# Where the prompt's expert steps stand among the sample's dense points: an explicit share for each point instead of a share by estimated duration

**Profile.** The page is one execution under the profiler, slowest core; times in us unless marked ns, Lnnn a source line. Parts: engine busy times, 40 slices in busy tenths (PEclk is TensorE's granted clock), DMA queues, the critical chain, the costliest instruction groups (busy, mean ns, idle before and its releaser), DMA issues.

```text
span 4780.6 us, 42013 instructions
## 1 busy us (share of the span) xinstructions
PE 3754.9 (79%) x12514; PEld 2014.8 (42%) x12514; DVE 3277.3 (69%) x7641; ACT 1566.6 (33%) x4574; POOL 1826.6 (38%) x1515
## 2 busy tenths in 40 slices
PE   7887789796797666767867679889599777777776
PEld 4546464446453233324533346445454233322222
DVE  1323698768898976666567768877889866755555
ACT  2321341001343434434333333100234444444444
POOL 2330132243344434454444323234244454444443
PEclk8989899898899888988988899999799899999999
DMA  7665377676899989999999767757699999999998
GB/s 272 209 226 206 145 287 285 251 294 229 339 420 406 386 334 399 417 410 390 385 420 420 283 250 282 297 210 276 254 375 412 407 399 417 410 415 421 422 421 345
DMA packets 231551, 1604.70 MB, mean 336 GB/s; under 512 B 27590, under 2 KB 29938, under 8 KB 42908
## 3 DMA queue, kind: packets, MB, share of 16 engines
q0 software_dynamic: 198016, 1395.87, 73.0%
q1 hardware_dynamic: 33308, 206.16, 11.1%
HBM read 1590.62 MB, written 11.30 MB: 335 GB/s over the span
## 4 chain that ended last, share of the span: by engine, by line
PE 34%; DMA 29%; DVE 24%; issue 6%; ACT 5%; POOL 2%; SPq 0%; ACTq 0%; DVEq 0%; POOLq 0%
DMA sb_arena<-in_peer_uv,sb_idx 15%; PE ps L1149 12%; DMA sb_gbufs<-in_peer_uv,sb_idx 11%; PE ps L1045 6%; DVE sb_gbufs L1965 5%; PE ps L1086 3%; DVE sb_arena L1965 3%; DVE sb_eacc L1988 3%; PE ps L726 2%; PE ps L753 2%; DMA sb_ring<-in_w_oab 1%; DVE sb_arena L1951 1%; ACT sb_small L1435 1%; DVE sb_arena L1953 1%; DVE sb_arena L1948 1%
## 5 line engine op out<-in xcount | busy, mean ns | idle before, releaser
L2208 POOL DMA_INDIRECT sb_gbufs<-in_peer_uv,sb_idx x768 | 1004.9, 1308 | 1741.3 <-DVE sb_eacc L1988 748.9
L1149 PE MATMUL ps<-sb_gbufs,sb_dge 128*128 128x512 f32 x1792 | 899.2, 652 | 288.7 <-ACT sb_dge L1456 285.1
L1149 PE MATMUL ps<-sb_arena,sb_dge 128*128 128x512 f32 x1792 | 875.7, 638 | 261.5 <-ACT sb_dge L1456 261.3
L2208 POOL DMA_INDIRECT sb_arena<-in_peer_uv,sb_idx x512 | 620.7, 1212 | 741.5 <-PE ps L1149 620.4
L1965 DVE CUSTOM_DVE_ANT_0 sb_gbufs<-sb_gbufs,sb_keep 128x1024 f32<-128x1024 f32 x512 | 626.3, 1236 | 371.2 <-DMA sb_gbufs<-in_peer_uv,sb_idx 369.5
L1965 DVE CUSTOM_DVE_ANT_0 sb_arena<-sb_arena,sb_keep 128x1024 f32<-128x1024 f32 x512 | 621.7, 1228 | 329.9 <-DMA sb_arena<-in_peer_uv,sb_idx 327.9
L1149 PEld LDWEIGHTS ps<-sb_gbufs,sb_dge 128*128 128x128 f32 x1792 | 356.9, 208 | 793.0 <-ACT sb_dge L1456 398.0
L1149 PEld LDWEIGHTS ps<-sb_arena,sb_dge 128*128 128x128 f32 x1792 | 349.5, 203 | 755.7 <-ACT sb_dge L1456 382.1
L1432 ACT ACTIVATE sb_small<-sb_small 128x2 f32<-128x2 f32 x512 | 104.1, 203 | 1510.3 <-DVE sb_small L1965 1507.8
L1988 DVE SCALAR_TENSOR_TENSOR sb_eacc<-sb_gbufs,sb_small,sb_eacc 128x1024 f32<-128x1024 f32 x315 | 412.5, 1309 | 7.5
L1439 ACT ACTIVATE sb_small<-sb_small 128x1 f32<-128x1 f32 x1024 | 340.5, 379 | 50.1 <-ACT sb_small L1435 2.2
(11 more groups left out here) (274 smaller groups left out, 4308.1 us busy)
## 6 DMA issues: line engine op xcount, KB each, us to landing
sb_ring<-in_w_wq SPq DMA_DIRECT2D x48, 1024.0 KB
sb_keep<-in_w_ada POOLq DMA_DIRECT2D x52, 512.0 KB, 6.2
sb_ring<-in_w_hy SPq DMA_DIRECT2D x24, 1024.0 KB
sb_ring<-in_w_oab SPq DMA_DIRECT2D x18, 1024.0 KB
sb_ring<-in_w_ga SPq DMA_DIRECT2D x16, 1024.0 KB
sb_ring<-in_w_gb SPq DMA_DIRECT2D x16, 1024.0 KB
sb_ring<-in_w_out SPq DMA_DIRECT2D x14, 1024.0 KB
sb_gbufs<-in_peer_uv,sb_idx POOLq DMA_INDIRECT x768
```

Of the source, the lines that this page charges most:

```text
L1149: q = pe.matmul(ps[:, c, :], dge[:, b, :], gbuf[b][:, D + c * 512:D + c * 512 + 512], start=(h == 0 and i == 0), stop=(h == HALVES - 1 and ...
L2208: nc.gpsimd.indirect_dma_start(out=gbuf[b], out_offset=None, in_=I["peer_uv"], in_offset=bass.IndirectOffsetOnAxis(ap=idx[:, col:col + 1], ...
```

**Timings so far.**

| | before |
|---|---|
| median of 3 runs | 4796.32 us (4787.72 to 4805.21) |
| profiled execution | 4782.38 us, span 4780.6 us |
| TensorE busy | 3754.9 us, 79% |
| VectorE busy | 3277.3 us, 69% |
| ScalarE / GpSimd busy | 1566.6 us, 33% / 1826.6 us, 38% |
| granted TensorE clock, mean | 0.917 |
| DMA | 1604.70 MB, mean 336 GB/s |
| chain that ended last | PE 34%, DMA 29%, DVE 24%, issue 6%, ACT 5% |

**Task.**

```python
def _peer(h, wq, sub_keys, u_tab, v_tab):        # 8 heads, 16 experts each: 128 rows per token
    q = (xt @ wq).reshape(T, P_HEADS, 2, KEY_HALF)
    s = jnp.einsum('thpk,hpnk->thpn', q, sub_keys)
    ...                                           # best 16 experts of each head: idx, g
    u = jnp.take(u_tab, i_i, axis=0)
    a = jax.nn.gelu(jnp.einsum('td,thkd->thk', x_i, u))
    return jnp.einsum('thk,thkd->td', a * g_i, jnp.take(v_tab, i_i, axis=0))

def _layer(x, mod, lp, rope, ctx):
    proj = (_rmsnorm(x, lp['norm_mix']) * (1 + scale1) + shift1) @ lp['w_in']
    cq, ckv, kr, hy_in, gates = jnp.split(proj, cuts, axis=-1)
    attn = _mla_attend(qn, qr, kn, kr_keys, v)
    hy = _hyena(hy_in, ...)                       # y = x2 * conv(x1 * conv(v)), each conv by FFT
    g_a, g_b = jnp.split(jax.nn.sigmoid(gates), 2, axis=-1)
    merged = g_a * (attn @ lp['w_oa']) + g_b * (hy @ lp['w_ob'])
    x = x + gate1 * (merged @ lp['w_out'])
    h2 = _rmsnorm(x, lp['norm_ffn']) * (1 + scale2) + shift2
    return x + gate2 * _peer(h2, ...), ckv, kr
```

**Modification.** The 260 units are laid by a new table of shares, one number for each D point. `spread` no longer takes a fraction of the paces at which to end. Nothing is computed otherwise, and the number of units is the same.

```diff
+    def share(self):
+        front, attention = [1, 6, 6, 6, 6, 2, 6, 6, 6, 6, 7, 8], [2] * (NH * self.nt) + [4]
+        first = [4] * 6 + [1] + [3] * 2 + [1] * 4 + [1] * 4 + [0] * 4 + [0, 2]
+        second = [0] + [2, 0, 0, 0] + [0] * EARLY + [0] * 4
+        end = [12, 3, 4] + [13] * 5 + [0.8] * (4 * self.nt) + [0] + [0] * 34
+        return front + attention + first + second + end
...
-def spread(pace, first, steps, end):
-    order, done, at, whole = [], 0, 0.0, sum(pace[first:]) * end
-    for k, us in enumerate(pace):
+def spread(share, first, steps):
+    order, done, at, whole = [], 0, 0.0, sum(share[first:])
+    for k, part in enumerate(share):
         order.append("D")
         if k >= first:
-            at += us
+            at += part
             while done < steps and (done + 0.5) * whole / steps <= at:
                 order.append("E")
                 done += 1
-    return order + ["E"] * (steps - done)
+    assert done == steps
+    return order
...
         wq = len(pace) - 2 * (NHP + 1)
-        end = sum(pace[:wq]) / sum(pace)
-        order = spread(pace, 0 if layer else 5, UNITS * (PAIRS + 1), end - 0.005)
+        assert len(GR[1].share()) == len(pace)
+        order = spread(GR[1].share(), 0 if layer else 5, UNITS * (PAIRS + 1))
```

**Outcome.** Change in run time: +1.8%.

The changed kernel takes 4878.93 us (4874.73 to 4881.45, 4 runs) beside 4793.64 us for the kernel before (4 runs): 1.0175 times as long, 95% interval 1.016 to 1.0191. The prediction was 4763 us. The profiled execution has a span of 4879.0 us. TensorE is busy 3794.1 us, VectorE 3276.5 us, which is what it was, and the mean granted clock is 0.905.

A forecast was written before the change was run, and what follows sets the result against it. The prediction held that no engine bounds the whole stretch, the limit changing from stage to stage. 36 us saved less 21 given back, taken as 15 to 20 us per layer, some 34 in all, gave 4763 us, range 4728 to 4798.

The forecast's parts named there:

- a front busy 29 of 48 us: Front: 17 more units, 25 us of work on VectorE busy 29 of 48 us, make it about 8 us longer.
- attention's 104 of 113: Attention: 11 more units, 16 us of work on VectorE busy 104 of 113 us, make it about 6 us longer.
- both engines nearly full: Gates: 29 more units, 43 us on VectorE busy 96 of 148 us, nearly fill TensorE and VectorE; 7 us longer.
- the strongest way to the other side: Gates bound by gathers and VectorE together: 15 us more per layer, with a longer front, gives about 4800 us.
- The convolutions: Convolutions lose about 37 units, 55 us of VectorE; only TensorE's idle 28 us can return, 12 taken.
- The outputs: Outputs lose 9 units, about 14 us of VectorE; TensorE's end comes 15 to 20 us sooner.
- The first queries: First queries lose 11 units and get 8 to 12 us shorter.
- The gain side: Savings in outputs, first queries and convolutions together: 36 us per layer.
- 36 us saved less 21 given back: Per layer: outputs, first queries and convolutions save; front, attention and gates give back; net 15 to 20 us.

**Why the prediction was wrong.**

**The place of the loss.** The main cause of the 85 us is the expert units that the new table adds to the front and attention: 28 units between the queries' projection and attention's end in the first layer (54 gathers where 40 stood) and 20 in the second (48 where 38 stood, of 25 units that its list adds to these points). Those stretches grew by 51.2 and 42.6 us, more than the whole loss. With these units alone put back, and the gates left crowded, the kernel took 4808.8 us, 0.17% over the kernel before, instead of 1.75%. With the gates alone put back it took 4828.1 us, 0.46% over.

**The step that failed.** The prediction weighed the added VectorE time against the stretch's idle VectorE time and let most of it vanish there: 25 us of units on a front busy 29 of 48 us was to cost 8, 16 us on attention's 104 of 113 was to cost 6. Measured was 51 in place of 14 in the first layer and 43 in the second. The added units cost their VectorE time in full, 41.4 and 29.8 us, and 10 and 13 us more. The idle time was there, but it wasn't room: in the first layer 24.3 of the 33 us were waits of a half-done pair of experts for its tanh, 22.5 of them in three pieces in which the tanh stood in ScalarE's list behind dense work that ended later. More units don't fill a wait that stands ahead of them in VectorE's own list, and the longest of these waits, 11.8 us, is still 11.2 us long in the changed kernel; they lengthen the way from the dense point before to the dense point behind. That is seen in the profile after: TensorE waits 20.1 us for the rotation of the queries (VectorE, L1648) where it waited 6.7, and 17.8 us once for the first softmax of attention, while VectorE works off two pairs of experts and waits 5.3 us for their gathers. The old and the new table with units of half the columns and half the bytes bear it out. With the new table VectorE is then busy only 122 of 178 us in front and attention, and 24.8 us of added busy time still made the stretch 31.1 us longer, with 56 us idle. So in this stretch a unit can't be priced by VectorE's idle share. By its size the cost is close to VectorE's serial time; that VectorE alone set it isn't shown, since the chain of work that ended last (followed back at each step to what came last) runs through 38.4 us of gathers there, where it ran through 9.2. The Trainium skill, "PSUM — Partial Sum Buffer", section "Engine vs sequencer instructions", says that the queues of ScalarE, VectorE and GpSimd are strictly first in, first out; these waits agree with it, 24.3 us of VectorE standing behind a tanh in the kernel before.

**The gates.** The prediction took 7 us for 29 more units on VectorE's free 52 us and had "both engines nearly full". Measured was 26.4 and 25.1 us. It named the gathers and VectorE together as the strongest way to the other side, at 15 us more for each layer, and here that was right in kind and a little small: 19 and 18 us more than its term. VectorE is busy 123 of 174 us; a further 18.4 us are waits for gathers and 24 us are waits for TensorE and ahead of the merges (18.2 and 5.9 us), 15.4 of them in one piece, which the added units don't fill. Of the chain of work that ended last gathers are 6% among the gates before and 36% after. Halving VectorE's columns alone leaves 19.8 us of the first layer's 26.4, halving the gathers alone 18.7, both leave 0.0; of the second layer's 25.1 us they leave 9.2, 6.6 and 0.1. The two costs of a unit are in one ring through four buffers: a gather waits for the add that frees its buffer, the next dot product waits for the gather. With one cost halved the other still holds part of the loss, most of it in the first layer. Halving a gather's bytes on the new list took its median time from issue to landing in front and attention from 6.7 us (5.5 to 12.1) to 5.1 us (3.9 to 10.8).

The Trainium skill, "DMA: Bandwidth & Descriptors", section "Anatomy of one DMA — SWDGE (gpsimd) path", gives 2.0 us and bytes over 436 thousand for one transfer issued by GpSimd. By its figures a transfer of 1 MB is estimated at 4.4 us, and halving it would take some 1.2 us off. The measured difference, 1.6 us, and a large part that doesn't depend on size agree in kind; the measured 6.7 us of a gather with others in flight is longer, and it decides.

**What was right.** The convolutions lost 37 units and gave 14.2 and 21.4 us, with 12 predicted for each layer. The outputs gave 11.8 and 10.1 us, with 15 to 20 predicted: a 13.0 us wait of TensorE for the last second norm stays. The first queries gave 6.2 us in one layer and none in the other, with 8 to 12 predicted. Together 32 and 31 us in the two layers, against 36 predicted (the terms themselves give 35 to 44). The gain side held within 5 us, but by errors that cancel: the convolutions gave back more than their term, the outputs and the first queries less.

**The balance.** By layer, 36 us saved less 21 given back was forecast. Measured were 32 saved and 78 given back in the first layer, 31 and 68 in the second. Nearly all of the miss lies on the side of what is given back, and in the first layer two thirds of it (37 of 57 us) in front and attention.

**What stays open.** How the price of a unit in front and attention divides between VectorE's time and the way of its buffer wasn't separated. With VectorE's work and the gathers of a unit both halved 37 us remain between the old and the new list, and they can't be charged to either. TensorE's granted clock in the first layer's front and attention fell from 0.95 to 0.82 as its waits grew, and its busy time for the same matmuls rose from 147.0 to 164.1 us: four score matmuls of 96x512 took 1.30 us or 2.45 us there, at a granted clock of 1.00 or 0.50, the clock's two levels (2.4 and 1.2 GHz). No run separates that share; with both costs halved the clock was 0.89 on the new list and 1.00 on the old. It isn't needed for the loss, though: with the gates alone put back this stretch is 48.6 us longer than in the kernel before, and the chain of work that ended last has 49 us of matmuls in it, where the kernel before has 47.

**What to carry to other kernels.**

Where engines follow one fixed order, price work put between two dependent points at no less than its full serial time on the engine that both need, unless the profile shows that this engine's next dense instruction would have waited longer anyway. Idle time counts as room only if its releaser stands on the other side, another engine's dense work that the added instructions may run beside; idle time inside the added chain itself can grow with it (here the waits for gathers, from 2.4 to 10.6 us). And when a chain runs through a ring of buffers, take away both costs of a turn before saying that one of them isn't the cause.

**What the hardware showed that I had not expected.**

Halving the elements of a dot product took it from 1220 to 686 ns and the weighted add from 1283 to 750 ns, so some 150 to 220 ns of each don't scale (worked out from the two sizes). A gather of half the bytes landed after 5.1 us instead of 6.7 (medians), so most of that time doesn't scale either.
